# Differential attention: VectorE combines the two softmaxes of a unit one unit later

**Trace summary.** The page is one execution under the profiler, slowest core; times in us unless marked ns, Lnnn a source line. Parts: engine busy times, 40 slices in busy tenths (PEclk is TensorE's granted clock), DMA queues, the critical chain, the costliest instruction groups (busy, mean ns, idle before and its releaser), DMA issues.

```text
span 2881.0 us, 39077 instructions
## 1 busy us (share of the span) xinstructions
PE 2703.5 (94%) x12660; PEld 2213.3 (77%) x12660; DVE 1767.1 (61%) x2424; ACT 1449.0 (50%) x2043; POOL 95.6 (3%) x99
## 2 busy tenths in 40 slices
PE   7988999989799997899999989999999999999998
PEld 5766777768678776787887888788778887778886
DVE  5544888966598885655544665555555555564554
ACT  4443766755377664554444525444544544554443
POOL 3200000000000001000000000000000000000000
PEclk9997999999799998999999999999999999999999
DMA  5444888954398894354554405465453654443653
GB/s 199 166 141 146 289 318 315 344 193 139 132 348 320 314 330 133 103 183 155 189 195 139 147 1 183 131 212 183 159 174 129 209 194 148 159 131 127 206 189 107
DMA packets 149571, 546.03 MB, mean 190 GB/s; under 512 B 16662, under 2 KB 16838, under 8 KB 149329
## 3 DMA queue, kind: packets, MB, share of 16 engines
q1 hardware_dynamic: 144432, 525.47, 52.8%
q0 software_dynamic: 4752, 17.99, 2.1%
q10 hardware_dynamic: 272, 1.05, 0.1%
HBM read 541.81 MB, written 2.62 MB: 189 GB/s over the span
## 4 chain that ended last, share of the span: by engine, by line
PE 81%; DVE 10%; ACT 3%; issue 3%; DMA 2%; POOL 1%; DVEq 0%; SPq 0%; POOLq 0%; ACTq 0%
PE bank L1662 23%; PE bank L1664 23%; PE bank L1663 22%; DVE low_w L921 3%; PE bank L1740 2%; DMA stage_w<-in_wide 1%; PE bank L2106 1%; PE bank L1850 1%; DVE low_d L927 1%; PE bank L1863 1%; PE bank L2152 1%; PE bank L2168 1%; PE bank L1819 1%; PE bank L2076 1%; ACT tmp L761 1%
## 5 line engine op out<-in xcount | busy, mean ns | idle before, releaser
L921 DVE TENSOR_TENSOR low_w<-stage_w,high_w 128x1024 fp32r<-128x1024 f32 x784 | 960.1, 1242 | 417.4 <-ACT high_w L556 390.3
L1662 PE MATMUL bank<-high_w,xh 128*128 128x512 f32 x2624 | 1055.7, 402 | 44.1 <-DVE low_w L921 18.0
L1664 PE MATMUL bank<-high_w,xl 128*128 128x512 f32 x2624 | 1030.6, 393 | 0.0
L1663 PE MATMUL bank<-low_w,xh 128*128 128x512 f32 x2624 | 1030.3, 393 | 0.0
L556 ACT ACTIVATE high_w<-stage_w 128x1024 fp32r<-128x1024 f32 x784 | 821.9, 1058 | 239.6 <-PE bank L1664 220.7
L1662 PEld LDWEIGHTS bank<-high_w,xh 128*128 128x128 f32 x2624 | 497.8, 190 | 166.2 <-issue 36.8
L1664 PEld LDWEIGHTS bank<-high_w,xl 128*128 128x128 f32 x2624 | 497.5, 190 | 107.3
L1663 PEld LDWEIGHTS bank<-low_w,xh 128*128 128x128 f32 x2624 | 498.6, 190 | 97.7 <-issue 0.5
L927 DVE TENSOR_TENSOR low_d<-stage_d,high_d 128x1024 fp32r<-128x1024 f32 x216 | 255.5, 1223 | 45.7 <-ACT high_d L563 45.7
L1662 PE MATMUL bank<-high_d,hidden_h 128*128 128x512 f32 x576 | 224.8, 390 | 2.8 <-DVE low_d L927 2.8
L1664 PE MATMUL bank<-high_d,hidden_l 128*128 128x512 f32 x576 | 224.3, 389 | 0.0
(11 more groups left out here) (250 smaller groups left out, 1934.5 us busy)
## 6 DMA issues: line engine op xcount, KB each, us to landing
stage_w<-in_wide SPq DMA_DIRECT2D x784, 512.0 KB, 4.7
stage_d<-in_down SPq DMA_DIRECT2D x216, 512.0 KB, 4.5
gain<-in_gains POOLq DMA_DIRECT2D x20, 512.0 KB, 4.9
skew<-proj POOLq DMA_DIRECT2D x1, 1536.0 KB, 6.8
h<-in_x SPq DMA_DIRECT2D x2, 512.0 KB, 5.9
proj<-in_hg_consts POOLq DMA_DIRECT2D x1, 1024.0 KB, 5.1
proj<-skew POOLq DMA_DIRECT2D x1, 1024.0 KB, 6.5
tmp<-in_mem POOLq DMA_DIRECT2D x1, 1024.0 KB, 6.8
```

Source lines behind the costliest of these rows:

```text
L921: vec.tensor_tensor(low_w[:, w], stage_w[:, w], high_w[:, w].bitcast(F32), ALU.subtract)\
L1662: pe.matmul(o, hi, wh, start=start, stop=False)
L1663: pe.matmul(o, hi, wl, start=False, stop=False)
L1664: return pe.matmul(o, lo, wh, start=False, stop=stop)
```

**Starting point.**

| what | before |
|---|---|
| median of three runs | 2882.65 us |
| the profiled execution: its time, its span | 2882.81 us, 2881.0 us |
| busy share of TensorE (matmul), VectorE, ScalarE | 94%, 61%, 50% |
| engines on the chain that ended last | PE 81%, DVE 10%, ACT 3% |
| first differential stage, six units with projection (1159.5 to 1194.3) | PE busy 31.13 us of 34.80, granted clock 0.99 |
| its last two units (1194.3 to 1203.0) | PE busy 5.27 us of 8.70, granted clock 0.50 |

**Task.**

```python
def diff_attention(h, w_in, w_out, lq1, lk1, lq2, lk2, subln_g, rel_bias, layer_idx):
    q, k, v = jnp.split(h @ w_in, 3, axis=-1)
    ...
    lam = (jnp.exp(jnp.sum(lq1 * lk1)) - jnp.exp(jnp.sum(lq2 * lk2)) + lam_init)
    def block(args):
        ...
        logits = jnp.einsum('bqhcd,bkhcd->bhcqk', q_blk, k) * scale + bias[None, :, None]
        logits = jnp.where(dist >= 0, logits, -jnp.inf)
        p = jax.nn.softmax(logits, axis=-1)
        attn = p[:, :, 0] - lam * p[:, :, 1]
        return jnp.einsum('bhqk,bkhd->bqhd', attn, v)
    ...
    o = rmsnorm(o, subln_g) * (1.0 - lam_init)
    return o.reshape(B, S, D_MODEL) @ w_out
```

**Change tried.** In units of two components VectorE's loop calls `combine` for the unit before, behind the masked scores of the current one; the last unit's combination stands behind the loop, ahead of the last squares.

```diff
@@ attention, VectorE
                     for c in range(C):
                         masked(C * j + c)
                     if C == 2:
-                        combine(j)
+                        if j:
+                            combine(j - 1)
                         if j >= 3:
                             square(j - 3)
                         if j == 6:
                             root_sums(0)
                         if j == 7:
                             norm_half(0)
...
                 else:
+                    combine(H - 1)
                     square(H - 3)
                     square(H - 2)
                     keep_half(after(s), 0)
```

**Estimate beforehand.** VectorE and ScalarE, not TensorE, were taken to close the loop, with ScalarE's queue setting unit length. Terms summed to 7 to 9 us per stage, 14 to 18 for two, giving 2898 us, range 2889 to 2909.

**Effect.** The edit cost 0.55% of the run time.

The kernel takes 2898.96 us after the change (median of four runs, 2894.4 to 2900.03), against 2882.41 us before, measured beside it. The ratio is 1.0055 with a 95% interval of 1.0041 to 1.0068: slower by 16.55 us. The work is the same; only its order changed.

The account below looks back on a forecast made before the run.

Parts of the forecast that it names:

- The wait that the change was to remove: In units with projection work, VectorE's 1.37 us wait for ScalarE's exponentials goes, but ScalarE's copy then needs the same unit's combination.
- Units 1 to 5, 0.5 to 0.95 us each: Loop: ScalarE's copy starts at 2.95 to 3.4 us, not 2.44, shifting high_w, low_w and next unit; 2.5 to 4.7 in all.
- Unit 0, 0.2 us less: First unit of a stage: 0.2 us shorter, as it has nothing to combine.
- Unit 6, 0.9 us more: Unit 6, without projection: ends about 0.9 us later, the square waiting for the head's copy behind the same chain.
- Unit 7, 3.6 us more: Last unit: combination behind previous combination, square and 1.29 us normalization ends at about 7.4 us, not 3.8; 3.6 added.
- The sum, 7 to 9 us for a stage: All unit terms together: 7 to 9 us lost in each attention stage, 14 to 18 for two.
- The way to the other side: Six units of both stages: transposes come early enough, shift hides, 1.37 us wait gained, 2866 us; faster by over 0.2%: 0.05.
- The dearer case: Loop: TensorE, idle longer, is granted a lower clock, costing still more; no size or separate chance given.

**Why the prediction was right.**

The kernel became 16.55 us slower by the medians, and 14.17 of it can be seen in the traces of the two attention stages. The main cause: a combination made one unit late comes onto the path, in the loop and again in the last two units. (A unit is one head; the first six, 0 to 5, also split weights for the projection.)

- In the loop, ScalarE's copy of the transposed probabilities needs the combination in the same unit and stands ahead of the weight split in ScalarE's queue. Units 1 to 5 grew by 5.34 us in the two stages. With the copy moved behind the split, and nothing else changed, they were 8.69 us shorter than that.
- In the last unit the last head itself waits for the late combination, which stands behind a square and a normalization: 6.44 us up to the second root of the norm. With the combinations of the last two units put back, the stages took 7.25 us less.
- Unit 6 grew by 2.73 us, since the late combination of unit 5 stands in it. Neither of these two edits gave that back. With only the combinations of units 6 and 7 late, unit 6 was 0.42 us shorter than before the change.

Less 0.34 us in unit 0, these make up the 14.17. The prediction had both places and, but for a part of unit 6, their mechanism. That the time came within 1 us of it (2898 forecast, 2898.96 measured) is partly luck: its sum was 14 to 18 us for the two stages, the traces show the low end, and some 2.4 us come from elsewhere.

Point by point:

- The wait that the change was to remove. The prediction said that VectorE's 1.37 us wait for the exponentials would go and that a new one would replace it. It did: the combination follows the masked scores at once, and VectorE then waits 1.50 us ahead of the square and 0.43 us ahead of its part of the split.
- Units 1 to 5, 0.5 to 0.95 us each. They grew by 0.53 to 0.54 us each, 2.66 in a stage. ScalarE's copy was forecast at 2.95 to 3.4 us into the unit and started at 2.95; TensorE's three transposes took 0.55 us, so the low end of the term held. The Trainium skill says in "PSUM — Partial Sum Buffer", section "Engine vs sequencer instructions", that the queues of ScalarE and VectorE are strictly first in, first out. The trace agrees: the split stood behind a copy that waited 0.42 us for TensorE, and started 3.65 us into the unit; with the copy put behind it, it started at 2.71.
- Unit 0, 0.2 us less: 0.17 less.
- Unit 6, 0.9 us more, since VectorE's square waits for the head's copy. This term was too small, and its mechanism only a part: the unit grew by 1.73 us in the first stage and 1.00 in the second. The square did wait, but it started only 0.48 and 0.11 us later in the unit than before. The larger part was left out: TensorE's scores of the next unit stand in its program behind the transposes and the head, which waited 4.30 us for the late combination, and VectorE then waited 1.20 us (0.85 in the second stage) for these scores. That 0.9 is near the second stage's 1.00 is luck.
- Unit 7, 3.6 us more. The last combination ended 7.00 us into the unit, not at 7.4, so the term was 3.22 us; the square ahead of it, put at some 5 us into the unit, started at 4.17. The mechanism was right: with the last combination put ahead of the square and the normalization it ended at 3.78 us, as before the change, and the stages took 3.06 and 2.81 us less (a single run).
- The sum, 7 to 9 us for a stage. The traces give 7.43 and, just under the forecast, 6.74. The medians differ by 16.55 us and not by 14.17; no trace explains the 2.4 us between. They are within the scatter of the runs (23 runs of the kernel before spread from 2876.78 to 2889.21 us).
- The way to the other side, that the gain would show because the copy had time to spare. The copy had none, but the gain is real and was lost only to ScalarE's order: with the copy behind the split, units 3 and 4 of the first stage took 4.93 and 4.92 us, where both took 5.36 before the change, and units 1 to 5 of both stages together were 3.35 us shorter than before it.
- The dearer case, a lower clock in the loop. It hardly came: TensorE's granted clock was 0.99 in the first stage from 1171 to 1191 us, in units 2 to 5. It was 0.66 around the end of unit 1 (1166.6 to 1171.0 us) and 1.00 in the same stretch of the second stage, and that unit was 6.10 and 6.11 us long. The lower clock did cost time behind the loop, in unit 6 of the first stage.

**What to carry to other kernels.**

When a step is put one turn later to free an engine of a wait, look for its consumers in the other engines' queues: a consumer that stood there with no time to spare now holds up everything behind it, even work that has nothing to do with the step. Move the consumer as well, behind the work that the loop needs; here, without that, the freed time was lost again. And treat the last turns by themselves: there the late step has no following work to hide behind, and here nearly all that stood ahead of it in the queue was paid. Each repair alone left the kernel slower than the 2881.99 us of before (median of 23 runs): 2886.86 us with the copy moved, 2890.65 with the last two combinations put back. No run had both; an estimate from the stage sums (14.17 less 7.73 and 7.25) puts that kernel within about 1 us of the one before.

**What the runs showed of the hardware.**

The same wait, 4.30 us of idle TensorE in unit 6 of the changed kernel, left two different clocks. The windows of the kernel after, for unit 6 of the first and the last part of unit 6 of the second stage (stretch and its length; busy us of PE, PEld, which is TensorE's weight load, DVE, ACT and POOL; granted clock; DMA share, GB/s):

```profile
1194.20:1200.36 6.16, 3.77 (x17) 2.83 (x17) 3.00 (x20) 2.69 (x11) 1.11 (x1) 0.59 0.27 86
...
2539.30:2542.40 3.10, 3.02 (x17) 2.12 (x17) 0.79 (x7) 1.08 (x5) 0.68 (x1) 0.64 0.23 91
```

In the first stage the three transposes after the wait took 0.90 us, the time that they take at the lower of the two levels (1.2 GHz; granted 0.50 in the stretch from 1196.5 to 1200.0); in the second they took 0.55 us, at the full clock (1.00 up to 2539.95), and the clock fell only behind them:

```profile
2539.38 0.55 PE L2095 MATMUL bank<-ident,tmp 128*128 128x128 f32 x3 [4.30 <-DVE tmp L1382]
2539.76 1.10 PE L2108 MATMUL bank<-proj 128*128 128x128 f32 x6
2540.79 1.66 PE L2078 MATMUL bank<-qk 64*128 64x128 f32 x8
```

```profile
2542.47 0.29 DVE L1364 CUSTOM_DVE_ANT_0 proj<-bank,proj 128x128 f32<-128x128 f32 x1 [0.85 <-PE bank L2078]
```

The next unit's scores, behind the transposes and the head's products, started 4.47 us into the unit in the first stage and 3.77 in the second; these 0.70 us are the difference between a unit of 6.16 us and one of 5.45. Why the clock fell earlier in one stage than in the other, no trace here shows. The length of the wait alone does not decide it: with ScalarE's copy behind the split the wait in unit 6 was shorter, 3.33 us, and the transposes took 0.90 us in both stages. A stage's tail is therefore worth reading in both of its instances before a term is taken from one of them.
